# Seven-product feed-forward: the weight slabs' last sum moved back, down slabs split in halves, down sums begun with the even tile, activation sums built in place

## The edit

- GpSimd: the last of the four weight sums of a tile (`zt = b21 + zt`) is made later: in the first tile of a round between the two down slabs, in the second tile after the quarters `b11` and `b21`.
- GpSimd and TensorE: a down slab of 1,024 columns is split and handed over in two halves of 512, each with its own `w_ready` and `w_used` count, so a round has 20 parts instead of 18.
- TensorE: five down sums are begun with the even tile's part, and only then is the odd tile's part waited for and added. The order of the banks of the down sums is changed to match.
- SyncE: slab 0 of a round may be loaded as soon as `b21` is split and the sums that read it are done.
- ScalarE and VectorE: the activation sums are built in the place of their own low part (`sums_of_x`, `xt`), in two batches, and the last of them during the first round's down sums.

```diff
-E_F = 4 + ROUNDS * 18 + 2
+E_F = 4 + ROUNDS * 20 + 2
...
-        DOWN = (X3, X4, GU, bank[6][:, 0:GW], bank[7][:, 0:GW])
+        DOWN = (bank[6][:, 0:GW], bank[7][:, 0:GW], X3, X4, GU)
...
             def load_rounds():
-                layer = layers.up()
-                for i in turns(sp, ROUNDS, 1, n=(n, 6), made=(made, 18)):
-                    before = made.at()
-                    load_when(0, before - 1)
+                for i in turns(sp, ROUNDS, 1, n=(n, 6), made=(made, 20), tees=(tees, 8)):
+                    before, turned = made.at(), tees.at()
+                    wait(sp, t_done, turned)
+                    load_when(0, before - 2 if not isinstance(i, int) else before - 1)
                     load_when(1, before)
-                    if isinstance(i, int):
-                        sp.wait_ge(sx_done, 16 * layer - 4)
                     sp.dma_start(raw_d, slab_of_stream()).then_inc(landed_d, 16)
-                    sp.wait_ge(w_ready, before + 3)
+                    sp.wait_ge(w_ready, before + 4)
                     sp.dma_start(raw_d, slab_of_stream()).then_inc(landed_d, 16)
-                    load_when(0, before + 8)
-                    load_when(1, before + 10)
-                    made.up(18)
+                    load_when(0, before + 10)
+                    load_when(1, before + 12)
+                    made.up(20)
+                    tees.up(8)
...
             def split_down(place, used):
                 pool.wait_ge(landed_d, 16 * downs.up())
-                pool.wait_ge(w_used, used)
-                ring.up()
-                divide(raw_d, wh[:, place, :], wl[:, place, :])
+                for half in range(2):
+                    quarter(raw_d[:, half * QUART:(half + 1) * QUART], 2 * place + half, used[half])
 
             def quarters_first(u0, u1):
...
                 quarter(zt[:, :], 1, u1)
+
+            def last_sum():
                 pool.wait_ge(w_ready, made.at())
                 combine(zt[:, :], b21, zt[:, :], ALU.add)
 
-            def quarters_rest(used):
-                quarter(b12, 2, used[0])
+            def quarters_rest(e, summed):
+
+                quarter(b12, 2, e - 3)
                 pool.wait_ge(w_ready, made.at())
                 combine(b12, b22, b12, ALU.subtract)
-                quarter(b12, 3, used[1])
-                quarter(b11, 0, used[2])
-                quarter(b21, 1, used[3])
-                quarter(zt[:, :], 2, used[4])
-                quarter(b22, 3, used[5])
+                quarter(b12, 3, e - 2)
+                quarter(b11, 0, e - 1)
+                quarter(b21, 1, e)
+                if not summed:
+                    last_sum()
+                quarter(zt[:, :], 2, e + 1)
+                quarter(b22, 3, e + 2)
 
             def split_rounds():
...
-                    before = ring.at()
+                    e = ring.at()
                     first = isinstance(i, int)
-                    quarters_first(before if first else before - 2, before if first else before - 1)
-                    split_down(1, before + 1)
-                    split_down(0, before + 3)
-                    quarters_rest([before + u for u in (4, 4, 5, 5, 6, 7)])
-                    quarters_first(before + 8, before + 9)
-                    quarters_rest([before + u for u in range(10, 16)])
+                    quarters_first(e if first else e - 2, e if first else e - 1)
+                    split_down(1, (e + 1, e + 1) if first else (e, e + 1))
+                    last_sum()
+                    split_down(0, (e + 2, e + 3))
+                    quarters_rest(e + 7, True)
+                    quarters_first(e + 10, e + 11)
+                    quarters_rest(e + 15, False)
...
-            def add_down():
+            def add_down(first):
                 for u in range(KT * G):
                     n, g = u // G, u % G
                     evacuated()
...
+                    if first and u % 5 == 2 and u < 20:
+                        s_last_sum(u // 5)
+                    elif first and u % 5 == 1 and u > 5:
+                        s_rest(S4, u // 5 - 1)
...
             def down_pair():
-                before = units.at()
-                for d in range(2):
-                    part()
-                    for n in range(KT // 2):
-                        for g in range(G):
-                            u = KT // 2 * G * d + G * n + g
-                            if u < G:
-                                pe.wait_ge(unit_free, before - 3 + u)
-                            elif u >= 5:
-                                pe.wait_ge(unit_free, before + u - 4)
-                            exact(DOWN[u % 5], 1 - d, 2 * n, ah[:, 0, cols(g)], al[:, 0, cols(g)], True, False)
-                            exact(DOWN[u % 5], 1 - d, 2 * n + 1, ah[:, 1, cols(g)], al[:, 1, cols(g)], False, True)\
-                                .then_inc(unit_done, 1)
+
+                before, parts = units.at(), ars.at()
+                pe.wait_ge(a_ready, parts + G)
+                part()
+                for u in range(5):
+                    if u >= 2:
+                        pe.wait_ge(unit_free, before - 5 + u)
+                    g = u % G
+                    exact(DOWN[u], 1, u // G * 2, ah[:, 0, cols(g)], al[:, 0, cols(g)], True, False)
+                pe.wait_ge(a_ready, ars.up(2 * G))
+                for u in range(5):
+                    g = u % G
+                    exact(DOWN[u], 1, u // G * 2 + 1, ah[:, 1, cols(g)], al[:, 1, cols(g)], False, True)                        .then_inc(unit_done, 1)
+                for u in range(5, KT * G):
+                    n, g = u // G, u % G
+                    if n % 2 == 0 and g == 0:
+                        part()
+                    pe.wait_ge(unit_free, before + u - 4)
+                    place, tile = 1 - n // 4, n % 4 * 2
+                    exact(DOWN[u % 5], place, tile, ah[:, 0, cols(g)], al[:, 0, cols(g)], True, False)
+                    exact(DOWN[u % 5], place, tile + 1, ah[:, 1, cols(g)], al[:, 1, cols(g)], False, True)                        .then_inc(unit_done, 1)
                 units.up(KT * G)
```

More of the change, by code:

```diff
@@ L248, in yoco_step @@
         xh = sb("xh", [P, KT, T], F32R)
+        xl_at = -(-nc.sbuf_base // 32) * 32
         xl = sb("xl", [P, KT, T], F32R)
+        xt = nc.alloc_sbuf_tensor_at("xt", [P, KT, T], F32, offset=xl_at)
         raw = sb("raw", [P, 2, SLAB])
@@ L416, in yoco_step @@
         raw_d = w.take(SLAB)
-        w.at -= SLAB
-        second = w.take(G, GW)
+        w.at = -(-w.at // 8) * 8
+        sums_of_x = work[:, w.at:w.at + 3 * 2 * 4 * GW].rearrange("p (s h k c) -> p s h k c", s=3, h=2, k=4)
         sx = nc.alloc_sbuf_tensor_at("sx", [P, 3, 2, 4, GW], F32R, offset=work_at + 4 * w.at)
@@ L423, in yoco_step @@
         praw = w.take(PK, T)
-        temps = [[ssq[:, i, :] for i in range(G)], [second[:, i, :] for i in range(G)]]
         u2, u3 = ssq[:, 0, :], ssq[:, 1, :]
@@ L492, in s_block, with s_sum @@
             return sx[:, s, part, k, :]
+        def s_sum(s, k):
+            if s == S4:
+                return xt[:, k, cols(1)]
+            return sums_of_x[:, s, 1, k, :]
         class Banks:
@@ L532, in load_x @@
                     .then_inc(s_xload[g], 16)
-            n, made, layers = Count(), Count(), Count()
+            n, made, tees = Count(), Count(), Count()
             def slab_of_stream(width=SLAB):
@@ L737, in quarters_first @@
                 quarter(zt[:, :], 1, u1)
+            def last_sum():
                 pool.wait_ge(w_ready, made.at())
                 combine(zt[:, :], b21, zt[:, :], ALU.add)
-            def quarters_rest(used):
-                quarter(b12, 2, used[0])
+            def quarters_rest(e, summed):
+                quarter(b12, 2, e - 3)
                 pool.wait_ge(w_ready, made.at())
                 combine(b12, b22, b12, ALU.subtract)
-                quarter(b12, 3, used[1])
-                quarter(b11, 0, used[2])
-                quarter(b21, 1, used[3])
-                quarter(zt[:, :], 2, used[4])
-                quarter(b22, 3, used[5])
+                quarter(b12, 3, e - 2)
[5 more added lines that the diff above has]
+                quarter(b22, 3, e + 2)
             def split_rounds():
-                for i in turns(pool, ROUNDS, 1, n=(n, 4), ring=(ring, 18), made=(made, 18), downs=(downs, 2),
+                for i in turns(pool, ROUNDS, 1, n=(n, 4), ring=(ring, 20), made=(made, 20), downs=(downs, 2),
                                tees=(tees, 8)):
-                    before = ring.at()
+                    e = ring.at()
                     first = isinstance(i, int)
-                    quarters_first(before if first else before - 2, before if first else before - 1)
-                    split_down(1, before + 1)
-                    split_down(0, before + 3)
-                    quarters_rest([before + u for u in (4, 4, 5, 5, 6, 7)])
-                    quarters_first(before + 8, before + 9)
```

(103 more changed lines are left out.)

## What the kernel has to compute

```python
D_MODEL = 1024
D_FF = ((8 * D_MODEL // 3 + 255) // 256) * 256        # 2816

def swiglu(xn, w_in, w_out):
    gu = xn @ w_in
    gate, up = gu[..., :D_FF], gu[..., D_FF:]
    return (jax.nn.silu(gate) * up) @ w_out

for layer in range(DEPTH):
    ...
    h = h + swiglu(rmsnorm(h, g_ffn[layer]), w_ffn_in[layer], w_ffn_out[layer])
    ...
```

## Baseline

| | before |
|---|---|
| median time, 3 runs | 3440.99 us (3440.87 to 3450.93) |
| profiled execution | 3442.89 us, span 3441.2 us |
| TensorE busy | 3140.1 us, 91% of the span, 24,038 matmuls |
| VectorE busy | 1978.7 us, 58% |
| GpSimd busy | 1523.0 us, 44% |
| ScalarE busy | 779.5 us, 23% |
| DMA | 241.40 MB moved, mean 70 GB/s |

### Its profile

The page is one execution under the profiler, slowest core; times in us unless marked ns, Lnnn a source line. Parts: engine busy times, 40 slices in busy tenths (PEclk is TensorE's granted clock), DMA queues, the critical chain, the costliest instruction groups (busy, mean ns, idle before and its releaser), DMA issues. The chain is left out here.

```text
span 3441.2 us, 60430 instructions
## 1 busy us (share of the span) xinstructions
PE 3140.1 (91%) x24038; PEld 2950.3 (86%) x24038; DVE 1978.7 (58%) x2837; ACT 779.5 (23%) x1361; POOL 1523.0 (44%) x1282
## 2 busy tenths in 40 slices
PE   7999999978999999999999979888989999999998
PEld 6889898868998999899999946557989989999987
DVE  4655656577555555556522279895375555555575
ACT  3111111122100001013300067775121010000042
POOL 4212122213766666762323322332336666677631
PEclk9999999989999999999999989999999999999999
DMA  3111111101111111111122456564101111111111
GB/s 107 45 39 45 45 45 45 45 21 36 38 55 43 37 37 49 37 55 50 44 99 87 154 199 219 192 228 166 43 31 43 42 49 43 37 49 37 49 56 69
DMA packets 74668, 241.40 MB, mean 70 GB/s; under 512 B 11138, under 2 KB 20354, under 8 KB 74114
## 3 DMA queue, kind: packets, MB, share of 16 engines
q1 hardware_dynamic: 66722, 214.85, 18.1%
q10 hardware_dynamic: 7776, 24.11, 1.8%
HBM read 212.59 MB, written 26.35 MB: 69 GB/s over the span
## 5 line engine op out<-in xcount | busy, mean ns | idle before, releaser
L1926 PE MATMUL psum<-xh,wh 128*128 128x352 f32 x3392 | 1123.3, 331 | 48.1 <-POOL wl L692 21.0
L1931 PE MATMUL psum<-xh,wl 128*128 128x352 f32 x3392 | 1100.4, 324 | 0.0
L1930 PE MATMUL psum<-xl,wh 128*128 128x352 f32 x3392 | 1100.2, 324 | 0.0
L690 POOL CAST wh<-raw 128x512 fp32r<-128x512 f32 (+1 forms) x340 | 263.3, 774 | 1259.2 <-PE psum L1926 1207.7
L1926 PEld LDWEIGHTS psum<-xh,wh 128*128 128x128 f32 x3392 | 646.7, 191 | 72.0 <-issue 49.7
L1930 PEld LDWEIGHTS psum<-xl,wh 128*128 128x128 f32 x3392 | 648.2, 191 | 2.1
L1931 PEld LDWEIGHTS psum<-xh,wl 128*128 128x128 f32 x3392 | 646.6, 191 | 0.0
L692 POOL TENSOR_TENSOR wl<-raw,wh 128x512 fp32r<-128x512 f32 (+1 forms) x340 | 569.6, 1675 | 27.2
L1926 PE MATMUL psum<-ah,wh 128*128 128x352 f32 x1248 | 434.2, 348 | 116.3 <-POOL wl L692 62.5
L1930 PE MATMUL psum<-al,wh 128*128 128x352 f32 x1248 | 425.2, 341 | 0.0
L1931 PE MATMUL psum<-ah,wl 128*128 128x352 f32 x1248 | 424.1, 340 | 0.0
(11 more groups left out here) (244 smaller groups left out, 4418.4 us busy)
## 6 DMA issues: line engine op xcount, KB each, us to landing
raw<-in_wstream SPq DMA_DIRECT2D x180, 512.0 KB, 3.3
h<-in_kT_cache SPq DMA_DIRECT2D x64, 512.0 KB, 5.0
h<-in_v_cache SPq DMA_DIRECT2D x64, 512.0 KB, 5.3
work<-in_wstream SPq DMA_DIRECT2D x40, 512.0 KB, 3.4
h<-in_xT SPq DMA_DIRECT2D x3, 1408.0 KB, 11.3
out_kT_out<-work ACTq DMA_DIRECT2D x8, 528.0 KB, 2.7
out_vT_out<-work ACTq DMA_DIRECT2D x8, 528.0 KB, 2.7
qT_scratch<-work ACTq DMA_DIRECT2D x8, 528.0 KB, 2.7
```

Of the source, the lines that this page charges most:

```text
L690: nc.gpsimd.tensor_copy(hi, src).then_inc(split_hi, 1)
L1926: ins = mm(out, wh[:, slot, ws], mh, start=first, stop=False, skip_group_check=resumed)
L1930: mm(out, wh[:, slot, ws], ml, start=False, stop=False, skip_group_check=resumed)
L1931: return mm(out, wl[:, slot, ws], mh, start=False, stop=last, skip_group_check=resumed)
```

## Measured

Change in run time: -4.5%.

The kernel after takes 3291.7 us (median of 4, 3288.2 to 3295.91) against 3445.96 us (median of 4): ratio 0.955, 95% interval 0.9522 to 0.9577, so 154 us less. The profiled execution of after spans 3290.8 us, 150.4 us less than that of before.

The account below looks back on a forecast made before the run. TensorE sets the pace in the feed-forward rounds but stops for GpSimd's splits, through order, not work. Stops of 95 us and about 50 us of clock make 145 us, less 1 us for costs: 3297 us, between 3275 and 3345.

Parts of the forecast that it names:

- 95 us of stops: TensorE's stops for GpSimd's weight splits, 62.5 us ahead of down parts and 32.2 us ahead of summed-activation parts, go nearly whole.
- 50 us for the clock: In 20 feed-forward rounds, the 1.2 GHz stretch behind the longer stop, costing 1.5 to 3.7 us a round, should go.
- the second stop: TensorE's 1.6 us a round ahead of parts on summed activations; moving the last weight sum takes it nearly whole.
- halves free the weight buffers earlier: Down slabs handed over in halves let GpSimd run some 2 us ahead by a round's second tile.
- an allowance of 1 us for cost: 1 us in all left for the added semaphores and the activation sums in the first rounds.
- The way to the other side: Moved sum and doubled splits delay later quarters; TensorE stops as long, clock fall included; half a microsecond more GpSimd work: 3450 us.

## Afterwards

### Why the prediction was right

**The main cause.** TensorE stopped twice a round for weight parts that GpSimd had not yet made, and behind the longer stop it ran at half clock. Both went. TensorE's idle time on GpSimd's splits fell from 115.6 to 22.3 us over the whole kernel (of what is left, all but 3 us lies ahead of other products), and TensorE's busy time, for the same 24,038 matmuls, from 3140.1 to 3098.7 us. That is 93 us and 41 us of the 150.4 us by which the profiled executions differ. It was done by order and size of hand-over; GpSimd itself is busy for 31 us more.

All of it lies in the 20 feed-forward rounds. These windows go from the first down product of a layer's first round to the first down product behind its tenth (length, then busy us of TensorE's matmuls and of the others, clock third from the end), two layers before and then two after:

```profile
818.67:1544.57 725.90, 672.79 (x4046) 663.10 (x4045) 393.98 (x583) 66.77 (x141) 482.70 (x433) 0.97 0.13 42
2542.44:3268.13 725.69, 672.26 (x4045) 663.13 (x4045) 393.55 (x583) 66.28 (x141) 483.39 (x433) 0.97 0.13 42
```

```profile
816.33:1466.60 650.27, 648.24 (x4046) 644.57 (x4045) 379.93 (x592) 67.27 (x142) 494.33 (x469) 1.00 0.13 47
2465.58:3116.93 651.35, 649.63 (x4046) 646.45 (x4045) 380.09 (x591) 66.64 (x142) 495.21 (x469) 1.00 0.13 47
```

The 20 rounds take 150.0 us less (1451.6 to 1301.6 us): 93 us of stops on GpSimd (96.0 to 2.9 us), 47 us of TensorE's busy time (1345.0 to 1297.9 us), and 10 us of stops on VectorE in the two first rounds (4.9 us each, gone after). The forecast was 95 us of stops and 50 us for the clock, less 1 us: 144 us, 3297 us against 3291.7 us measured.

**The stops, forecast 95 us.** Ahead of the down products and the summed-activation products the stops on GpSimd went from 62.5 and 32.2 us to 2.4 and 0.5 us: 92 us. That neither the moved sum nor the half slabs do this alone is shown by three runs. On these two groups the idle time on GpSimd was 94.7 us before, 62.3 us with the moved sum alone in the kernel before, 53.5 us with the down slabs whole again and the sum moved, 29.1 us with the sum put back and the halves kept, and 2.9 us after. In time: the moved sum alone brings 63 us (3379.0 against 3441.9 us), and whole slabs cost 64 us (3355.9 against 3291.7 us). Putting the sum back costs 41 us (3333.1 us), of which 33 us lie in the rounds.

**How they went was only partly as forecast.** The prediction gave the second stop (summed activations, second tile) to the moved sum. In the kernel before with the moved sum alone it did shrink, from 1.55 to 0.39 us, but a new stop of 1.55 us opened at the third product of the next round, since TensorE came there sooner and GpSimd did not. With the sum put back and the halves kept, the second stop was at most 0.17 us in a later round: it goes without the moved sum. The forecast that halves free the weight buffers earlier and put GpSimd about 2 us ahead proved right, and worth about as much as the earlier hand-over: with whole slabs 24.6 us of stops came back ahead of the summed-activation products, beside 28.9 us ahead of the down products. With halves one more quarter of 1.9 us is split during the down sums, and at the second tile GpSimd is 1.7 us ahead (handed over at 1057.57, wanted at 1059.28 us).

**The clock, forecast 50 us.** Before, the granted clock is 0.52 in the 6.1 us behind the stop of 3.54 us and 1.00 in the 10 us that follow; these are windows of TensorE and the others, clock third from the end:

```profile
1113.70:1119.80 6.10, 6.09 (x21) 6.09 (x22) 1.45 (x3) 0.00 (x0) 2.50 (x2) 0.52 0.27 86
1119.80:1130.00 10.20, 10.20 (x66) 10.20 (x65) 5.33 (x11) 0.00 (x0) 2.43 (x3) 1.00 0.00 0
```

Before, each of the 18 stops ahead of the down products (3.2 to 3.6 us) went with such a stretch. After, the clock is 1.00 in every round but a layer's first, and with the sum put back it is 1.00 behind 17 of 18 stops of 1.4 to 1.8 us. So the slow stretch hung mostly on the length of the stop here, and the moved sum or the halves alone nearly end it: with the moved sum alone the clock fell in one later round, for 3.4 us at a stop of 2.03 us, and with the halves and the sum put back in one too, for 3.4 us behind a stop of 1.80 us. In the round shown, the down products take 25.7 us behind the stop (1113.71 to 1139.44 us) and 23.1 us after the change (1078.76 to 1101.82 us). The price was somewhat less than forecast. Of the 47 us of busy time in the rounds not all is the clock: with the sum put back, at a clock of 1.00 but for the one stretch, TensorE's busy time there is 6 us above after (1304.2 against 1297.9 us). That leaves about 40 us, an estimate, against the 50 us. Three matmuls take 0.88 us at 1.2 GHz and 0.48 us at 2.4 GHz in the trace. The Trainium skill's page "TensorE: Matmul & The Clock Gate" (Part 1, "Wait — 56ns, not 53.3ns?") gives the distance of two back-to-back starts as the columns over 1.2 GHz when cold, and as the columns over 2.4 GHz and about 2.5 ns when warm. For 352 columns that is an estimate of 293 and 149 ns; the trace agrees when cold (0.88 / 3 = 293 ns) and has about 160 ns (0.48 / 3) when warm, which is what these products go by.

**What the sum left out.** The prediction gave the activation sums and the even tile first nothing, and an allowance of 1 us for cost. They brought something in the first round of each layer. There before has two stops of TensorE on VectorE, 4.5 and 4.9 us; after has one, of 4.8 us, so about 9 us went in two layers. The moved sum with whole slabs and these other parts runs at 3355.9 us, and without them at 3379.0 us; in the rounds that is 26 us, 16 of them in the two first rounds. The even tile first has little of that: the kernel after with its down sums in plain order, each taking its even and its odd tile in turn, took 3301.0 us beside 3294.6 us on the same chip, with overlapping intervals. The stop of 4.9 us stayed away there too. How the rest divides between the activation sums and the earlier load of slab 0 was not tried; that the stops that went are on VectorE speaks for the activation sums, but does not show it. Nor was it tried whether the halves need the earlier load of slab 0 for their lead: the run with the halves and the sum put back keeps it. That the forecast came within 6 us is in part luck: about 10 us too much for the clock and the 10 us left out here cancel.

**The way to the other side** (the moved sum pushes the later quarters back, and TensorE stops there as long as before) did happen in small, and only without the halves: that is the 1.55 us stop at the third product, with the moved sum alone. With halves GpSimd has the lead to bear it, and the one stop that remains in a round is 0.2 us.

### What to carry to other kernels

Where one engine feeds another in a fixed order, look at each stop for work that stands ahead of the awaited hand-over and is used only later, and move it; then see where the consumer, now sooner, stops next. Try handing over and giving back buffers in smaller pieces: a smaller piece also lets the producer start its next piece earlier, and here that lead was worth about as much as the earlier hand-over, for 18 us more of GpSimd's time (1554.0 us against 1535.5 us with whole slabs). Only halves were tried. A stop ahead of TensorE is to be priced with the slow matmuls behind it: here 3.5 us of idle time cost 2.7 us more in the round shown.

### What the runs showed of the hardware

In this kernel each of the 18 stops of 3.2 to 3.6 us that TensorE made ahead of its down products went with 3.4 or 6.8 us at 1.2 GHz. Stops of 0.2 to 1.7 us within the rounds, up to three in a round of 69 us, left the granted clock at 1.00. Between these the length alone did not tell: a stop of 1.81 us left it at 1.00, one of 1.80 us was followed by 3.4 us at 0.51, and one of 2.03 us went with as much.

Over the eight traces of the kernel before, the kernel after and its variants, the first weight sum of the feed-forward comes between 795.8 and 808.2 us, though no variant's edit touches what lies ahead of it; two traces of the same kernel after have 795.8 and 797.8 us. The down sums in plain order came 12 us late there in one trace and 5 us in the other. So a difference under half a per cent here needs a side-by-side run, and is best read in the stretch that the edit touches.
